# Row maximum, h scaling, gain load, u loads and casts moved in a decoder-block kernel

**Profiler page.** One profiled execution on the slowest core, in us unless ns is written; L12 is line 12 of the kernel. 1 busy time (PEld: TensorE's weight loads), 2 busy tenths in 40 slices (PEclk: granted clock), 3 DMA queues, 4 the chain that ended last, 5 costly groups with the idle time before them and its releaser, 6 DMA issues.

```text
span 2590.8 us, 41080 instructions; the slowest of 8 cores (2576.5 to 2590.8 us)
## 1 busy us (share of the span) xinstructions
PE 2434.0 (94%) x12992; PEld 1195.3 (46%) x12992; DVE 1528.3 (59%) x2445; ACT 808.6 (31%) x1630; POOL 438.8 (17%) x630
## 2 busy tenths in 40 slices
PE   4988889977999989999999999999999999999998
PEld 2445668633444434444444444444444444444443
DVE  5567786575888777777777120017888777710003
ACT  5634443565666422222222000012222222200002
POOL 0135676532232000000000000000000000000002
PEclk9989899989999999999999999999999999999999
DMA  9627867545888775454454855537888654464447
GB/s 265 142 66 127 134 108 125 137 121 156 207 205 216 194 134 118 84 95 82 86 94 87 182 106 110 110 79 162 171 173 174 147 93 87 89 115 77 78 74 267
DMA packets 235007, 341.75 MB, mean 132 GB/s; under 512 B 163760, under 2 KB 172336, under 8 KB 213168
## 3 DMA queue, kind: packets, MB, share of 16 engines
q0 software_dynamic: 32400, 173.09, 37.2%
q1 hardware_dynamic: 202400, 166.05, 25.2%
HBM read 406.13 MB, written 63.96 MB: 181 GB/s over the span
## 4 chain that ended last, share of the span: by engine, by line
PE 77%; DVE 8%; issue 5%; DMA 4%; ACT 4%; POOL 1%; SPq 1%; DVEq 0%; POOLq 0%; ACTq 0%
PE ps L661 40%; PE ps L687 23%; PE ps L453 3%; PE ps L442 3%; PE ps L626 2%; DMA xt.30_72<-x 2%; PE ps L464 2%; DVE ast.25_67 L1057 1%; DVE ast.24_66 L1057 1%; DVE hn.151_193 L1118 1%; ACT hn.151_193 L1592 1%; DVE Ab.148_190 L1097 1%; DMA uscr<-ust.74_116 1%; DMA hnT.152_194<-hn.151_193 1%; DVE xr.146_188 L1109 1%
## 5 line engine op out<-in xcount | busy, mean ns | idle before, releaser
L1226 DVE TENSOR_TENSOR hf.243_285<-ps,gpo.198_240 128x512 f32<-128x512 f32 x16 | 11.1, 692 | 249.9 <-ACT junk.153_195 L1640 236.6
L661 PE MATMUL ps<-hnT.152_194,wsm.159_201 128*128 128x512 bf16 x528 | 121.1, 379 | 0.2 <-issue 0.2
L661 PE MATMUL ps<-hnT.152_194,wsm.160_202 128*128 128x512 bf16 x528 | 121.1, 379 | 0.0
L661 PE MATMUL ps<-hnT.152_194,wsm.162_204 128*128 128x512 bf16 x528 | 121.1, 379 | 0.0
L661 PE MATMUL ps<-hnT.152_194,wsm.161_203 128*128 128x512 bf16 x528 | 121.1, 379 | 0.0
L1640 ACT ACTIVATE ps<-ps 128x512 f32<-128x512 f32 x32 | 18.6, 582 | 291.9 <-DVE ev.184_226 L1219 140.6
L1163 DVE TENSOR_TENSOR wsm.162_204<-raw.158_200 128x1024 bf16<-128x1024 bf16 x110 | 74.9, 684 | 47.6 <-PE ps L687 47.6
L1640 ACT ACTIVATE junk.153_195<-ps 128x512 bf16<-128x512 f32 x16 | 9.6, 597 | 256.1 <-PE ps L687 256.1
L661 PEld LDWEIGHTS ps<-hnT.152_194,wsm.159_201 128*128 128x128 bf16 x528 | 51.5, 98 | 62.9 <-issue 1.1
L661 PEld LDWEIGHTS ps<-hnT.152_194,wsm.161_203 128*128 128x128 bf16 x528 | 51.7, 98 | 62.3
L661 PEld LDWEIGHTS ps<-hnT.152_194,wsm.162_204 128*128 128x128 bf16 x528 | 51.7, 98 | 62.3
(11 more groups left out here) (1453 smaller groups left out, 6143.9 us busy)
## 6 DMA issues: line engine op xcount, KB each, us to landing
raw.155_197<-w_gate POOLq DMA_DIRECT2D x22, 1024.0 KB, 8.1
raw.156_198<-w_up POOLq DMA_DIRECT2D x22, 1024.0 KB, 8.1
raw.158_200<-w_gate POOLq DMA_DIRECT2D x22, 1024.0 KB, 8.5
raw.157_199<-w_up POOLq DMA_DIRECT2D x22, 1024.0 KB, 8.4
woscr<-w_o POOLq DMA_DIRECT2D x16, 512.0 KB, 11.4
xr.146_188<-x SPq DMA_DIRECT2D x8, 1024.0 KB, 6.0
xr.147_189<-x SPq DMA_DIRECT2D x8, 1024.0 KB, 6.2
hscr<-xr.146_188 SPq DMA_DIRECT2D x8, 1024.0 KB, 4.5
```

Of the source, the lines that this page charges most:

```text
L661: mi = mm(ps[:, (2 + p) % 8, :], lhsT=lhs[:, c, :], rhs=rhs[:, c, :], start=(c == 0), stop=(c == 7))
```

**Old kernel.**

| what | value |
|---|---|
| time, median of 3 runs | 2594.1 us |
| profiled execution: its time, its span | 2592.34 us, 2590.8 us |
| TensorE busy | 2434.0 us (94% of the span) |
| VectorE busy | 1528.3 us (59%) |
| ScalarE busy | 808.6 us (31%) |
| GpSimd busy | 438.8 us (17%) |
| TensorE busy from 200 to 400 us | 172.76 us of 200 |
| TensorE busy from 500 to 700 us | 167.52 us of 200 |
| TensorE busy from 700 to 900 us | 183.28 us of 200 |

**Task.**

```python
xn = rms_norm(x, g_pre_mix)
q, k, v, u = split(xn @ w_in)
attn = sliding_window_attention(rotary(q), rotary(k), v, sinks)   # window 128, 16 heads of 64
z = gelu(s5_ssm(u, ...))
ssm = z * sigmoid(z @ w_glu + b_glu)
mix = concat(rms_norm(attn, g_attn_out), rms_norm(ssm, g_ssm_out)) @ w_o
h = x + rms_norm(mix, g_post_mix)
out = h + rms_norm((silu(hn @ w_gate) * (hn @ w_up)) @ w_down, g_post_ffn)   # hn = rms_norm(h, g_pre_ffn)
```

**Patch.**

`row_max` is issued ahead of `out_gain` in VectorE's slot. `h_norm` of a tile goes from the slot `cb == 3` to the next slot, behind the next tile's `row_sum`; the semaphore counts, the transposes of `hn` and the loads of x follow it. The load of `gpm` goes from SyncE's queue to GpSimd's, in two halves with a semaphore each. In the SSM stage the u loads are issued ahead of the second K store, the casts of `w_o` three slots later and those of `w_glu` two.

```diff
--- before.py
+++ after.py
@@ -1092,6 +1092,8 @@
                 ve.wait_ge(p_op, S + 1)
                 if S == 0:
                     ve.wait_ge(d_gp, 16)
+                if S == 2:
+                    ve.wait_ge(d_glu, 32)
                 if cb in (0, 2) and tt >= 1:
                     ve.wait_ge(v_xr, 4 * tt - 2 + cb // 2)
                 tt_(out=Ab[:, cs], in0=ps[:, cb % 2, :], in1=gpm[:, cs], op=ALU.mult).then_inc(v_ab, 1)
@@ -1331,14 +1333,14 @@
                 attention(z)
                 if tt >= 0 and cb == 1:
                     residual(tt, 0)
+                maximum(z - 1)
                 out_gain(S - 1)
-                maximum(z - 1)
                 if tt >= 0 and cb == 0:
                     row_sum(tt)
                 if tt >= 0 and cb == 1:
                     residual(tt, 1)
-                if tt >= 0 and cb == 3:
-                    h_norm(tt)
+                if tt >= 1 and cb == 0:
+                    h_norm(tt - 1)
                 if S == 59:
                     for n in range(5):
                         weight_sum(0, n)
@@ -1579,7 +1581,7 @@
 
             def out_rstd(tt):
                 r = sc(26 + tt % 2)
-                se.wait_ge(v_xr, 4 * tt + 1)
+                se.wait_ge(v_xr, max(1, 4 * tt))
                 act(out=r, in_=sc(24 + tt % 2), func=AF.Ln, bias=sva[:, 1, tt:tt + 1]).then_inc(a_hr, 1)
                 se.wait_ge(a_hr, 5 * tt + 1)
                 act(out=r, in_=r, func=AF.Exp, scale=-0.5).then_inc(a_hr, 1)
@@ -1942,10 +1944,10 @@
                     load_h(1, 8, 64)
                 if S == 29:
                     load_h(2, 9, 80)
-                if 9 <= S <= 24:
-                    cast_wo(S - 9)
-                if S in (26, 27, 28, 29):
-                    cast_glu(S - 26)
+                if 12 <= S <= 27:
+                    cast_wo(S - 12)
+                if S >= 28:
+                    cast_glu(S - 28)
             ge.wait_ge(p_pj, 96)
             ge.dma_start(out=wglu[0][:, :, :], in_=w_glu[0].rearrange("p (c n) -> p c n", c=4)).then_inc(d_glu, 16)
             for n in range(48, 80):
@@ -1969,6 +1971,10 @@
                 if n in (18, 20):
                     ge.wait_ge(v_gm, 16)
                     load_wo(6 + (n - 18) // 2)
+            ge.wait_ge(p_gl, 32)
+            for i, s in enumerate((d_gp, d_glu)):
+                cs = slice(1024 * i, 1024 * i + 1024)
+                ge.dma_start(out=gpm[:, cs], in_=gvecs[1:2, cs].partition_broadcast(128)).then_inc(s, 16)
             for S in range(64):
                 z = 48 + S
                 if z - 1 in SC and z - 1 >= 48:
@@ -2067,7 +2073,7 @@
                     sy.wait_ge(v_gm, 32)
                 else:
                     sy.wait_ge(d_hs[tt % 2], 16 * (tt // 2))
-                    sy.wait_ge(v_xr, 4 * (tt - 2) + 4)
+                    sy.wait_ge(v_xr, 4 * (tt - 2) + 5)
                 dma(out=xrs[tt % 2][:, :], in_=x[tsl(tt), :]).then_inc(d_xr[tt % 2], 16)
 
             def store_h(tt):
@@ -2075,7 +2081,7 @@
                 dma(out=hscr[tsl(tt), :], in_=xrs[tt % 2][:, :]).then_inc(d_hs[tt % 2], 16)
 
             def turn_h(tt):
-                sy.wait_ge(v_xr, 4 * tt + 4)
+                sy.wait_ge(v_xr, 4 * tt + 5 if tt < 15 else 64)
                 dma(out=hnT[:, :, tsl(tt)], in_=hn[:, :], transpose=True).then_inc(d_hn, 16)
 
             def spill(i):
@@ -2146,9 +2152,9 @@
                 load_x(tt)
             turn_a(1)
             store_k(0)
-            store_k(1)
             for b8 in range(3):
                 load_u(b8)
+            store_k(1)
             for S in range(32):
                 for half in (2 * S - 2, 2 * S - 1):
                     if half >= 0:
@@ -2179,7 +2185,6 @@
                 S = z - 48
                 if S == 0:
                     sy.wait_ge(p_gl, 32)
-                    dma(out=gpm[:, :], in_=gvecs[1:2, :].partition_broadcast(128)).then_inc(d_gp, 16)
                     load_res(0)
                     dma(out=gpf[:, :], in_=gvecs[2:3, :].partition_broadcast(128)).then_inc(d_gbc, 16)
                     load_res(1)
@@ -2190,10 +2195,10 @@
                 tt, cb = S // 4 - 1, S % 4
                 if S >= 4 and cb == 1:
                     store_h(tt)
-                if S >= 4 and cb == 3:
-                    turn_h(tt)
-                    if tt + 2 < 16:
-                        load_res(tt + 2)
+                if S >= 8 and cb == 0:
+                    turn_h(tt - 1)
+                    load_res(tt + 1)
+            turn_h(14)
             store_h(15)
             turn_h(15)
             for i in range(4):
```

**Estimate beforehand.** TensorE was taken to set the time, waiting in the projection stage on a chain through VectorE and ScalarE. Gains of 8 + 4 + 4 - 2 + 1 = 15 us gave 2579 us, within 2560 to 2596.

**Outcome.** The edit cost 0.63% of the run time.

The changed kernel takes 2611.69 us, a median of 5 runs (2607.26 us at the fastest), against 2594.7 us before: a ratio of 1.0063, 95% interval 1.0045 to 1.0080. It is slower, by about 17 us or 0.6%.

A forecast was written before the change was run, and what follows sets the result against it.

The forecast's parts named there:

- The maximum issued ahead of the eviction lets the probabilities start earlier: Projection stage, VectorE: row maximum no longer stands behind the projection's eviction, 0.69 us each; part of 8 us gained.
- the 8 us: Projection stage, 690 to about 840 us: gain counted as about half of TensorE's 15.6 us of waits.
- The wait that the change should have halved: TensorE, 690 to about 840 us: 12.1 us for probabilities plus 3.5 us for squares, 15.6 us.
- The scaling falls into the gap where VectorE waits for the reciprocal root: Projection stage: h scaling, 1.86 us of VectorE, moves to where VectorE waits anyway, opening the loop; part of 8 us.
- The 80 us ahead of 690 us: Projection stage before 690 us: same pattern of waits, estimated 4 us more gained by the same share.
- The gain vector's load from another queue, in halves: First eviction waits 14.5 us for its gain vector, about 9 us of it hidden; the new load gives back 4 us.
- The end: Next to last scaling and transpose come a slot later, and the last tile's statistics wait for that transpose: 2 us lost.
- K store and casts: The K store and the casts: put at a gain of 1 us.
- The strongest other way: h scaled beside the row sum delays residual, maximum and eviction; about 1 us per tile, tail 4 us: 2610 us; no chance given.

The follow-up runs named there:

- the exchange on ScalarE: ScalarE takes a slot's probabilities ahead of its projection's square: 2593.62 us on the changed kernel with the h scaling put back, 2599.47 us on the changed kernel (single values).

**Why the prediction was wrong.**

The prediction was 2579 us (2560 to 2596); measured were 2611.7 us. The main cause of the loss is that both moves lengthen the loop through VectorE and ScalarE that paces the projection stage. With only the gain load, u loads and casts changed, that stage took 291.7 us (ratio of time 0.9956); with the maximum moved as well 307.2 us, with the scaling moved instead 310.7 us, and with all of it 314.8 us, against 297.0 us before. Against the 291.7 us the early maximum accounts for 15.5 us of the changed kernel's stage, and the moved scaling adds 7.6 us, 5.8 us of them at the end of the stage; taken in the other order the scaling accounts for 19.0 us and the maximum adds 4.1 us. About half of the loss shows as waiting and half as slower matmuls: from the kernel before to the changed one TensorE's idle time in the stage grew from 29.7 to 39.3 us, and its busy time from 271.1 to 279.5 us, as its granted clock fell (last section).

- **The maximum issued ahead of the eviction lets the probabilities start earlier (a share of the 8 us gained): the step that failed.** It looked at VectorE's order alone. ScalarE's program takes the square of the slot's projection before its probabilities, so the probabilities still waited for the eviction, which the maximum now delays. With the maximum behind the eviction, square and maximum ran side by side; now maximum, eviction, square and probabilities follow one another, and the wait for probabilities in the slot with the residual grew from 1.27 to 2.24 us. Taking the probabilities first on ScalarE brought the stage with the early maximum from 307.2 to 294.7 us, which shows this for 12.5 of the 15.5 us; the other 3.0 us stay open. The Trainium skill, "TensorE: Matmul & The Clock Gate", section "Architectural detail: the array is 16× 32×32, not 1× 128×128", says that ScalarE and VectorE work their queues strictly in order. The trace agrees: ScalarE was idle for 4.47 us, and for the last 1.06 us of it the maximum was finished.
- **The wait that the change should have halved (15.6 us): read in the wrong place.** Of this sum the 3.5 us for the squares do not lie between 690 and 840 us, where the prediction put them, but behind 840 us, at the end of the stage; between 690 and 840 us TensorE waited about 12 us, all of it for probabilities.
- **The scaling falls into the gap where VectorE waits for the reciprocal root (the rest of the 8 us): wrong.** That gap already held the attention's division, and of it only 0.53 us was idle. The scaling takes 2.35 us there (the 1.86 us used for the sum was the chain's share of it), and the residual, the next eviction and the next probabilities stand behind it: row sum to residual went from 1.9 to 3.5 us. With the maximum left behind the eviction, this move alone made the stage up to the last scores 12.1 us longer; with the maximum ahead only 2.0 us, so the two delays overlap. In its old place the scaling stood where VectorE would next wait for the projection: with the scaling gone from there, VectorE was idle for 1.86 us ahead of that eviction (scaling moved, maximum put back). With both put back, the eviction ahead of the scaling waited 0.46 us for the projection and the one behind it not at all. The row of the 1.86 us:

```profile
742.41 0.69 DVE L1099 TENSOR_TENSOR Ab.148_190<-ps,gpm.149_191 128x512 f32<-128x512 f32 x1 [1.86 <-PE ps L626]
```

- **The 80 us ahead of 690 us (4 us gained):** the same loop, so the same error in sign. From 610 to 690 us the waits for probabilities went from 6.0 to 6.9 us, and the granted clock fell in parts of that stretch, as the last section shows.
- **The gain vector's load from another queue, in halves (4 us gained): right.** The projection's first wait of 7.0 us for a bank, behind the 14.5 us wait for the vector, is gone, and with the gain load, the u loads and the casts changed alone the stage is 5.3 us shorter than before.
- **The end (2 us lost): right in kind, too small.** From the last scores to the last projection matmul it went from 59.6 to 67.4 us, 7.8 us. With the scaling put back it took 61.6 us, with the scaling moved and the maximum put back 67.4 us, with both put back 59.6 us. In this part the slots are short, and the transpose of a later scaling lands when ScalarE wants to start the next tile's statistics; the squares that free the projection's banks stand behind these. In the kernel before ScalarE has no such wait in this part on any core, in the changed kernel one of 2.8 to 4.5 us on each; TensorE's waits for the squares there grew from between 3.3 and 4.4 us to between 8.4 and 10.1 us. The changed kernel's timeline of ScalarE (rows between left out):

```profile
873.41 1.91 ACT L1594 ACTIVATE hn.151_193<-xr.146_188 128x2048 bf16<-128x2048 f32 x1 [4.50 <-DMA hnT.152_194<-hn.151_193]
...
876.00 0.58 ACT L1580 ACTIVATE ps<-ps 128x512 f32<-128x512 f32 x1
```

- **K store and casts (1 us gained): not seen.** TensorE's wait for u (2.7 to 5.5 us on the 8 cores before, median 3.5) is gone, but its wait for the z loads rose from at most 2.9 us (median 1.0) to between 3.4 and 9.1 us (median 4.6). With both moves put back it is between 3.3 and 8.9 us too, so it came with the u loads or the casts. The projection starts at 587.3 us against 583.0 us, but the single cores lie between 575 and 594 us in the two kernels, so that is no clear difference. Which of these parts does what stays open.
- **The strongest other way**, a residual delayed by the scaling at 2610 us, named one of the two mechanisms and nearly the time; it had been put down as the less likely case. That the time agrees is partly luck: this way took 1 us a tile and 4 us at the end, for the scaling alone, where with both moves a tile lost 1.4 us and the end 7.8 us, and it leaves out the cost of the early maximum.

**What to carry to other kernels.**

Before an operation is moved ahead on one engine, look at what its reader's own program does first: an engine that works in order gets no earlier result out of an earlier operand while an instruction ahead of the reader still waits for the operand that was put back. A gap in an engine's timeline is free only if nothing on the loop stands behind it; look for the row after the gap, and for the work that already fills it. Operations that run side by side on two engines because of their order can become a series when two lines are exchanged.

**What the runs showed of the hardware.**

A longer wait of TensorE can cost more than itself, since its granted clock can fall behind it. From 630 us to the end of the stage the kernel before shows a granted clock of 1.00. In the changed kernel TensorE waits 2.32 us for probabilities up to 640.67 us:

```profile
640.67 1.01 PE L597 MATMUL ps<-kT.4_46,qT.3_45 64*128 64x256 bf16 x4 [2.32 <-ACT Pb.133_175 L1549]
```

Around it the clock is (windows of 2 us: length, busy time and instructions of TensorE, its weight loads, VectorE, ScalarE and GpSimd, granted clock, DMA share, GB/s):

```profile
638.00:640.00 2.00, 0.35 (x2) 0.00 (x0) 1.99 (x4) 1.17 (x3) 0.00 (x0) 1.00 0.85 293
...
642.00:644.00 2.00, 2.00 (x6) 0.73 (x5) 0.00 (x0) 1.82 (x4) 0.00 (x0) 0.50 1.10 423
...
648.00:650.00 2.00, 2.00 (x12) 0.92 (x12) 1.78 (x5) 0.40 (x1) 0.00 (x0) 1.00 0.00 0
```

The clock is at 0.50, the lower level of 1.2 GHz, right after the wait, and back at 1.00, 2.4 GHz, by 648 us; in between two projection matmuls take 1.06 us, where they take 0.59 us after it:

```profile
643.29 1.06 PE L626 MATMUL ps<-Wo.140_182,qT.3_45 128*128 128x512 bf16 x2
...
649.55 0.59 PE L626 MATMUL ps<-Wo.140_182,qT.3_45 128*128 128x512 bf16 x2
```

So a wait that grew by 1 us was followed by some 6 us at or near half the clock. It did not happen at every such wait: after one of the same 2.32 us up to 746.65 us two projection matmuls take 0.59 us at once.

The kernels side by side show the two together. In the kernel before and the one with both moves put back, where the longest wait for probabilities is 1.4 us, the granted clock from 630 us to the last scores is 1.00 on all 16 cores. In the three kernels with waits of 2.1 to 2.3 us (changed, maximum moved, scaling moved) it is between 0.94 and 0.98 on 23 of 24 cores; with the exchange on ScalarE, where the longest waits are 1.4 to 1.8 us, it is 0.99 or 1.00. Over the whole stage TensorE's idle time grew by about 9.6 us from the kernel before to the changed one, and the busy time of the same matmuls by about 8.4 us (sums of the two parts' medians over 8 cores). Which of the waits lowers the clock, and why not each, the runs do not show.
